# First V weights at the head of SyncE's queue, first piece of x on ScalarE's queue, nine warm-up products

### What is the reference?

```python
def block(x):
    h = rmsnorm(x, norm1_g)
    q, k, v, gate_b, gate_c, u = split(h @ w_in)
    attn = group_rmsnorm(dilated_attention(heads(q) * HEAD_DIM ** -0.5, heads(k), heads(v)), attn_out_g)
    y = group_rmsnorm(gate_b * causal_dwconv(gate_c * u, mix_conv_w), conv_out_g)
    x = x + concat(attn, y) @ w_out
    h = rmsnorm(x, norm2_g)
    gate, val = split(causal_dwconv(h @ ffn_up, ffn_conv_w))
    x = x + (silu(gate) * val) @ ffn_down
    return rmsnorm(x, final_norm_g)
```

### What was edited?

It swaps two DMA issues: the V weights of k = 0 (256 KB) are now the first on SyncE's queue, ahead of the rest of x, and `head` goes on ScalarE's queue. The number of warm-up products goes from 12 to 9. Nothing else is changed.

```diff
-WARM_UP = 12
+WARM_UP = 9
...
-            sp.dma_start(head[:], head_d).then_inc(head_in, 16)
+            load_wv(0)
             load_x(0)
             for k in range(1, KT):
                 load_wv(k)
...
-            act.dma_start(wv_raw[:, 0, :], wv[0]).then_inc(wv_in[0], 16)
+            act.dma_start(head[:], head_d).then_inc(head_in, 16)
             act.preload_act_table_set("natural_log_exp_and_others")
```

### What did one profiled run look like?

The page is one execution under the profiler, slowest core; times in us unless marked ns, Lnnn a source line. Parts: engine busy times, 40 slices in busy tenths (PEclk is TensorE's granted clock), DMA queues, the critical chain, the costliest instruction groups (busy, mean ns, idle before and its releaser), DMA issues.

```text
span 272.2 us, 4918 instructions; the slowest of 8 cores (271.5 to 272.2 us)
## 1 busy us (share of the span) xinstructions
PE 265.4 (98%) x1958; PEld 238.2 (88%) x1958; DVE 160.9 (59%) x390; ACT 98.0 (36%) x196; POOL 5.7 (2%) x20
## 2 busy tenths in 40 slices
PE   8999999999999999999999999999999999999992
PEld 8788888888787887799999999999999999999981
DVE  2696661475553425552421569997777777777772
ACT  2885360421130302342413643343323224223263
POOL 2000000032000000000000000000000000000000
PEclk9999999999999999999999999999999999999997
DMA  6999999094221050699999899999999999333002
GB/s 163 290 265 248 314 337 304 34 308 138 59 75 73 0 154 2 164 302 328 331 334 352 239 312 318 292 358 332 327 296 339 339 332 308 126 90 143 0 0 81
DMA packets 17015, 59.94 MB, mean 220 GB/s; under 512 B 1888, under 2 KB 2272, under 8 KB 16864
## 3 DMA queue, kind: packets, MB, share of 16 engines
q1 hardware_dynamic: 16704, 59.16, 68.6%
q10 hardware_dynamic: 288, 0.46, 0.5%
HBM read 59.08 MB, written 0.52 MB: 219 GB/s over the span
## 4 chain that ended last, share of the span: by engine, by line
PE 93%; DMA 2%; DVE 1%; ACT 1%; issue 1%; SPq 0%; ACTq 0%
PE score L951 29%; PE bank L951 15%; PE bank L887 8%; PE bank L888 7%; PE bank L889 7%; PE score L887 2%; PE bank L912 2%; PE bank L916 2%; PE bank L913 2%; PE score L888 2%; PE score L889 2%; PE score L912 2%; DMA x_raw<-in_xt 2%; PE score L916 2%; PE score L913 2%; PE bank L1046 2%
## 5 line engine op out<-in xcount | busy, mean ns | idle before, releaser
L951 PEld LDWEIGHTS score<-h_norm,b_early 128*128 128x128 f32 x320 | 37.2, 190 | 0.6
L951 PE MATMUL score<-h_norm,b_early 128*128 128x130 f32 x320 | 37.4, 274 | 0.0
L669 DVE TENSOR_TENSOR wd_lo<-wd_raw,wd_hi 128x1024 fp32r<-128x1024 f32 x21 | 25.6, 1218 | 0.0
L547 ACT ACTIVATE act_z<-z_g 128x128 f32<-128x128 f32 x22 | 6.8, 310 | 49.3 <-DVE z_g L716 49.3
L514 ACT ACTIVATE wd_hi<-wd_raw 128x1024 fp32r<-128x1024 f32 x22 | 22.9, 1043 | 0.0
L951 PEld LDWEIGHTS bank<-h_norm,b_early 128*128 128x128 f32 x160 | 18.6, 190 | 0.3
L887 PE MATMUL bank<-wd_hi,a_hi 128*128 128x512 f32 x44 | 18.9, 429 | 0.0
L951 PE MATMUL bank<-h_norm,b_early 128*128 128x130 f32 x160 | 18.7, 274 | 0.0
L888 PE MATMUL bank<-wd_lo,a_hi 128*128 128x512 f32 x44 | 17.3, 393 | 0.0
L889 PE MATMUL bank<-wd_hi,a_lo 128*128 128x512 f32 x44 | 17.2, 392 | 0.0
L887 PE MATMUL bank<-h_hi,wk_hi 128*128 128x512 f32 x40 | 16.1, 402 | 0.0
(11 more groups left out here) (201 smaller groups left out, 525.1 us busy)
## 6 DMA issues: line engine op xcount, KB each, us to landing
b_early<-in_wb SPq DMA_DIRECT2D x37, 512.0 KB, 13.4
wd_raw<-in_wd SPq DMA_DIRECT2D x22, 512.0 KB, 9.9
b_late<-in_wb SPq DMA_DIRECT2D x15, 512.0 KB, 13.6
a_ring<-in_wa SPq DMA_DIRECT2D x8, 512.0 KB, 7.1
b_early<-in_wa SPq DMA_DIRECT2D x8, 512.0 KB, 15.4
x_raw<-in_xt SPq DMA_DIRECT2D x7, 512.0 KB, 5.7
wk_raw<-in_wk SPq DMA_DIRECT2D x4, 512.0 KB, 5.6
bias<-in_bias SPq DMA_DIRECT2D x1, 2048.0 KB, 10.2
```

Source lines behind the costliest of these rows:

```text
L547: act.activation(act_z[:, i % 2, :], z["g"][:, i % 2, :], ACT.Silu).then_inc(silu_done, 1)
L669: dve.tensor_tensor(wd_lo[:, n], wd_raw[:, n], wd_hi[:, n].bitcast(F32), ALU.subtract).then_inc(wd_made, 1)
L951: ins = pe.matmul(p, tile[:, k, :], rhs(k), start=first and k == ks[0], stop=last and k == ks[-1])
```

### How fast was the old version?

| what | value |
|---|---|
| time, median of 3 runs | 273.8 us (273.71 to 273.94) |
| the profiled execution's own time | 273.98 us |
| its span on the slowest core (core 5) | 272.2 us |
| spans of cores 0 to 7 | 271.5, 271.5, 272.1, 272.0, 271.9, 272.2, 271.9, 271.7 us |
| TensorE busy | 265.4 us, 98% of the span |
| VectorE, ScalarE busy | 160.9 us (59%), 98.0 us (36%) |
| chain that ended last | PE 93%, DMA 2%, DVE 1%, ACT 1%, issue 1% |
| waits of TensorE that the trace lists | 1.0 us for its first constant, 0.5 us for `h_hi` before L912 |

### What happened to the run time?

The kernel needs nearly the same time, 0.39% more.

The change made the kernel slower: 275.09 us (median of five) against 273.83 us for the kernel before. The ratio, from the executions that count, is 1.0039 with a 95% interval of 1.0023 to 1.0055.

A forecast was written before the change was run, and what follows sets the result against it. TensorE, 98% busy, was taken to set the end, so the gain is how much earlier L912 begins on the slowest core: 273.8 - 0.2 = 273.6 us, range 272.8 to 274.5.

The forecast's parts named there:

- sum for the slowest core: Whole kernel: 0 from the shorter warm-up, about 0.2 us where the slowest core does not wait for x; 273.6 us.
- 0 from the warm-up: Start-up before L912: on core 5 a shorter warm-up gains 0, as L912 waits for the rest of x anyway.
- strongest way to slower: Start-up into L912: idle gaps around the `head` products keep some core slow; about 274.7 us, chance of slower 0.23.

### Why was the prediction wrong?

The forecast was 273.6 us with a range of 272.8 to 274.5 and no change as the likeliest case; measured were 275.09 us, and the ratio to the kernel before says 0.39% slower (interval 0.23% to 0.55%).

**The main cause.** Nine warm-up products keep TensorE busy until 4.85 us, and the first piece of x and the V weights are ready as late as 6.05 us. On a core where they are late TensorE falls idle, and if its clock (1.2 or 2.4 GHz) has not risen by then, it can stay at 1.2 GHz for microseconds. The slowest core of the profiled execution was idle for 0.70 us and then ran 512-column matmuls 0.43 us apart until 9.49 us; a neighbour, idle for 0.46 us, ran them 0.23 us apart from 6.74 us on. The span of the one was 272.8 us, those of the other seven 270.8 to 271.6. With twelve warm-up products and the new order of the loads kept, the kernel took 273.67 us, 1.0002 of before (0.9992 to 1.0011), and none of 80 cores took 272.8 us or more, against 6 of 32 with the change. With six products and the new order, seven of eight cores were still at the lower clock when the second group of products began (the six token tiles that wait for the rest of x), and the kernel took 275.11 us. That fewer warm-up products cost the time is shown by these runs. That it is the idle stretch before the rise, and not their number alone, rests on profiles: with nine products, all three cores that were late into the second group had such a stretch, but 13 others had one and were not late.

**Where the time goes.** Against the slowest core before, the slowest core of the profiled execution began the second group 0.14 us later (8.63 against 8.49 us), and the next four matmuls took 1.40 us (8.63 to 10.03) in place of 1.00 (8.49 to 9.49): 0.54 of the 0.6 us between the spans, 272.8 and 272.2. Against itself with the clock up the loss is larger. Its six products of the first piece took from 5.91 to 8.63 us, 2.72 us; on a neighbour with the clock up they took from 5.66 to 7.21, 1.55 us. The rest of x was scaled at 8.12 us, and on other cores the second group began 0.14 us after that point, so 0.8 us of the 1.17 us between them would have been waited for anyway, and 0.4 us were lost (8.63 against 8.26). With the 0.4 us behind it that is an estimated 0.8 us, without which the same core would have ended near 272.0 us, within the 271.5 to 272.2 us of the kernel before. The profiled execution was the mildest of the four (274.55 us); the other three had slowest cores of 273.1 to 273.3 us, 0.3 to 0.5 us later still, and there is no trace of them.

**What held.** The prediction put the end of nine warm-up products near 4.85 us and the first product near 5.2 us; the first product began between 4.71 and 6.10 us on the eight cores. It said that cores which did not wait for the rest of x would gain up to 0.8 us and that little of this would show in the time; in the profiled executions the spans of seven cores fell by 0.4 to 1.1 us, and the time did not follow. It said that the order of the loads changes nothing for the slowest core; with that alone the ratio was 1.0002. And the slowest core was the one whose rest of x landed last, at 7.18 us, as it had been before (7.41 us).

**The step that failed.** The sum for the slowest core was "0 from the warm-up": it was assumed that this core's second group begins when the rest of x is there, whatever the warm-up does, and that TensorE loses nothing behind that point. It lost about 0.4 us before it and 0.4 us behind it. The warm-up was counted as work to be shortened, and what it does for the clock was left to the "strongest way to slower", with a chance of 0.23. That way named the right mechanism, with the right sign: with idle gaps some core stays at the lower clock. Its terms were too small and its chance too low. It priced a pair of matmuls at 1.19 us in place of 0.94 us, but the clock rose in the middle of the pair of 0.94 us (a first pair took 0.70 to 0.76 us where the clock was up), and the row of a pair runs on past the start of the next; by the starts, a pair costs 0.85 us in place of 0.46. Its chance was not worked out from the eight cores, of which one is enough: 6 of 32 cores were late, and each of the four executions that count had one, the same core each time.

**What could have been read beforehand.** In the trace of before, the row of the warm-up shows that the clock rises at a different time on each core: its twenty-four records took 4.49 and 4.63 us on two cores, where it had risen early, and 5.37 to 5.49 us on the other six, one of which ran even its first pair of real products at the lower rate. And the high part of the V weights was ready only at 5.45 to 6.20 us on four cores, which puts an idle stretch there by subtraction: 4.85 to 6.20 us on the worst. Rows of cores 2, 6 and 3, in this order:

```profile
0.99 4.49 PE L894 MATMUL bank<-mean_all 128*128 128x128 f32 x24 [0.99 <-POOL mean_all L478]
...
0.99 4.63 PE L894 MATMUL bank<-mean_all 128*128 128x128 f32 x24 [0.99 <-POOL mean_all L478]
...
5.77 0.43 DVE L676 CAST wv_hi<-wv_raw 128x512 fp32r<-128x512 f32 x1 [5.77 <-DMA wv_raw<-in_wv]
```

Both facts together say that some core in eight would fall idle before its clock rises. They do not say that it would then stay at the lower clock; of three such cores in the profile of the change, one did.

**What stays open.** Nine products with the old order of the loads gave a ratio of 1.0022 (0.9998 to 1.0046): four of nine executions had a core of 272.9 us or more and took 274.92 to 275.27 us, the others 273.55 to 274.30. With the whole change all four had one. Whether the new order adds to it, by letting the first piece of x land last, could not be told: both comparisons on one chip fell on chips whose clock was held down, and the shares of late cores come from separate submissions. Open, too, is whether an idle stretch or only the number of products counts: with three more warm-up products behind the wait, the one comparable execution took 275.58 us and had one late core. And it is open what decides, among cores that fall idle before their clock rises, which of them stays at the lower level.

### What carries over to other kernels?

Warm-up products are there to be busy until the data come, not to be few: set their number by the latest landing of the first operands on any core, not by the mean. A little too many costs only what the first real product waits (the median core was at 271.5 us with twelve and 271.1 with nine); too few can cost every matmul at the lower clock until it rises. And where the time is that of the slowest of eight cores, read a start-up change on all eight timelines, and ask how likely it is that at least one of them meets the bad case.

### What was unexpected of the hardware?

- Idle time after the clock's rise did no harm in the start-up of any trace here, and before it only on some cores. With the change, core 7 was idle for 1.42 us before its first product and ran it at full rate (0.73 us for the pair, the next pairs 0.47 us apart): its warm-up had already taken less time than on most others (3.69 us against 4.21), so its clock was up. In the kernel before, core 2 was idle for 1.10 us between 6.9 and 8.0 us and went on at full rate. Core 3 of the change, idle for 0.70 us before the rise, stayed at the lower clock until after 9.4 us; cores 1 and 5, idle for 0.55 and 0.46 us after a warm-up of the same 4.21 us, did not. Core 7 of the change:

```profile
0.99 3.69 PE L894 MATMUL bank<-mean_all 128*128 128x128 f32 x18 [0.99 <-POOL mean_all L478]
...
6.10 0.73 PE L904 MATMUL score<-wv_hi,h_hi 128*128 128x512 f32 x2 [1.42 <-ACT h_hi L528]
```

- The granted clock in the windows reads 1.00 for the first 10 us of core 3, while the spacing of its matmuls shows 1.2 GHz. The start-up clock has to be read from the starts of like matmuls. The windows of core 3 with the change (stretch, length, busy time of PE, PEld, DVE, ACT and POOL, granted clock, DMA share, GB/s):

```profile
0.00:5.00 5.00, 4.01 (x18) 3.92 (x18) 0.00 (x0) 1.28 (x1) 1.70 (x12) 1.00 0.57 129
5.00:10.00 5.00, 4.30 (x11) 3.27 (x11) 2.83 (x5) 3.33 (x6) 0.00 (x0) 1.00 1.00 299
```

The Trainium skill ("TensorE: Matmul & The Clock Gate", section "Seeing it yourself") warns that the clock's trace events have been seen to be unreliable; here that is so for the rise at the start, which they don't show. The section "What's actually happening" of the same page says that the lower clock is the default and activity releases it; this case agrees: on cores 2 and 6 of the change the 18 warm-up records ran from 0.99 us to the first product at 4.85 us, 0.21 us each, and three such products behind the wait, in the kernel that had them there, took 1.65 us on the late core and 0.94 us on two whose clock was up.
